# RMSNorm factors spread over the partitions by a repeated column times the identity, and at the second block of the second unit

### What does this kernel compute?

```python
def rmsnorm(x, gain):
    y = x * lax.rsqrt(jnp.mean(x * x, axis=-1, keepdims=True) + EPS)
    return y * gain

h = x + 0.5 * swiglu(rmsnorm(x, ffn1_norm), w1, w3, w2)
proj = rmsnorm(h, mix_norm) @ w_in            # q, k, v, gates, SSD inputs
...                                           # retention; SSD with rmsnorm(ys, ssd_norm)
h = h + concat(ret_out, ssd_out) @ w_out
att = attention(rmsnorm(h, x_norm) @ w_xq, keys and values of rmsnorm(mem, mem_norm))
h = h + att @ w_xo
h = h + 0.5 * swiglu(rmsnorm(h, ffn2_norm), w1, w3, w2)
y = rmsnorm(h, final_norm)
```

### What was edited?

Before, VectorE multiplies the identity by the reciprocals into a matrix of up to 128 x 640 (`diag`, kept in the space of `sq`), and TensorE multiplies a matrix of ones by it. After, that multiplication is gone: TensorE takes one column of reciprocals, repeated 128 times by a stride of zero, as its weights and the identity as what moves. Both give the same spread factors. In the stages that follow mix, x and ffn2 the spread moves from behind the fifth block of the second unit to behind its second block. In the stage of ffn1 the column sums move from behind the fifth block of the second unit to its end, right ahead of the spread, which stays there.

```diff
--- before.py
+++ after.py
@@ -234,7 +234,6 @@
         sq_sum = sb("sq_sum", [P, T])
         rstd = sb("rstd", [P, T])
         row_std = sb("row_std", [P, 2, TOKT + MT + 1])
-        diag = sq[:, :, :].rearrange("p a c -> p (a c)")[:, 0:TOKT * P].rearrange("p (t c) -> p t c", t=TOKT)
         ident, ones = (square[:, i * P:(i + 1) * P] for i in range(2))
         inv_d, inv_512, eps = (square[:, 2 * P + i:2 * P + i + 1] for i in range(3))
         fold = square[:, 2 * P + 8:2 * P + 8 + LOW]
@@ -406,7 +405,7 @@
         sq_added = sem("sq_added")
         rows_done = sem("rows_done")
         row_std_done = sem("row_std_done")
-        diag_done = sem("diag_done")
+        inv_made = sem("inv_made")
         spread_done = sem("spread_done")
         rstd_done = sem("rstd_done")
         xf_done = sem("xf_done")
@@ -487,7 +486,7 @@
                 for a in range(width // n):
                     cut = slice(a * n, (a + 1) * n)
                     mm = three(ps[:, (b + a) * BANK:(b + a) * BANK + n], w_h, w_l, m_h[:, cut], m_l[:, cut], s, e)
-                if within and kk == blocks // 2:
+                if within and kk == 1:
                     within()
             return mm
 
@@ -510,9 +509,9 @@
                                           i * (RING // per_tile // 2) + (stage.freed + tile // 2))
                     tile_products(j, blocks, b, operand, (j % per_tile) * blocks, first, last, width,
                                   (ready, ready0) if tile == 0 else None,
-                                  (lambda: (norm_rows_pe(norm, inv_d) if norm == "ffn1" else norm_spread_pe(norm)))
-                                  if norm and j == 1 else None).then_inc(unit_done, 1)
-                    if norm and norm != "ffn1" and j == 0:
+                                  (lambda: norm_spread_pe(norm)) if norm and norm != "ffn1" and j == 1 else None
+                                  ).then_inc(unit_done, 1)
+                    if norm and j == int(norm == "ffn1"):
                         norm_rows_pe(norm, inv_d)
                     if norm == "ffn1" and j == 1:
                         norm_spread_pe(norm)
@@ -581,21 +580,20 @@
             nc.scalar.wait_ge(rows_done, NORM_AT[name] + 1)
             nc.scalar.activation(root, bank(6, n), ACT.Sqrt, bias=eps).then_inc(row_std_done, 1)
 
-        def norm_diag_dve(name):
+        def norm_inv_dve(name):
             root, inv, n = row_parts(name)
-            r = NORM_AT[name]
-            nc.vector.wait_ge(row_std_done, r + 1)
-            nc.vector.reciprocal(inv, root).then_inc(diag_done, 1)
-            nc.vector.wait_ge(diag_done, 2 * r + 1)
-            nc.vector.tensor_tensor(diag[:, 0:n, :], ident.unsqueeze(1).to_broadcast([P, n, P]),
-                                    inv.unsqueeze(2).to_broadcast([P, n, P]),
-                                    ALU.mult).then_inc(diag_done, 1)
+            nc.vector.wait_ge(row_std_done, NORM_AT[name] + 1)
+            nc.vector.reciprocal(inv, root).then_inc(inv_made, 1)
+
+        def spread_column(out, inv, columns):
+
+            return nc.tensor.matmul(out, inv.to_broadcast([P, P]), ident[:, columns], start=True, stop=True)
 
         def norm_spread_pe(name, b=4):
-            nc.tensor.wait_ge(diag_done, 2 * NORM_AT[name] + 2)
+            _, inv, _ = row_parts(name)
+            nc.tensor.wait_ge(inv_made, NORM_AT[name] + 1)
             for t, (_, n, to) in enumerate(row_tiles(NORM_COLS[name])):
-                mm = nc.tensor.matmul(ps[:, b * BANK + to:b * BANK + to + n], ones, diag[:, t, 0:n],
-                                      start=True, stop=True)
+                mm = spread_column(ps[:, b * BANK + to:b * BANK + to + n], inv[:, t:t + 1], slice(0, n))
             mm.then_inc(spread_done, 1)
 
         def norm_rstd_act(name, b=4):
@@ -626,7 +624,7 @@
             norm_rstd_act(name)
 
         def norm_of_h_dve(name):
-            norm_diag_dve(name)
+            norm_inv_dve(name)
             nc.vector.wait_ge(rstd_done, NORM_AT[name] + 1)
 
         def h_tile_act(name, n, i=None):
@@ -2097,7 +2095,7 @@
             put(11, "dve", lambda: gated_add_dve(4))
             put(12, "pe", lambda: norm_rows_pe("ssd", inv_512))
             put(12, "act", lambda: norm_rows_act("ssd"))
-            put(12, "dve", lambda: norm_diag_dve("ssd"))
+            put(12, "dve", lambda: norm_inv_dve("ssd"))
             put(13, "pe", lambda: norm_spread_pe("ssd", 6))
             put(13, "act", lambda: norm_rstd_act("ssd", 6))
             put(14, "act", lambda: mem_v_act(0))
@@ -2157,7 +2155,7 @@
         def xkv_dve():
             for k in range(8):
                 gained_lo("mem", k, mem_t[:, k, :], m_tile(x_hi, k), m_tile(x_lo, k), SPLIT0["mem"] + k + 1)
-            norm_diag_dve("mem")
+            norm_inv_dve("mem")
             ssd_b_dve(NCH - 1)
             nc.vector.wait_ge(rstd_done, NORM_AT["mem"] + 1)
             steps = slots("dve")
```

### What did one profiled run look like?

The page is one execution under the profiler, slowest core; times in us unless marked ns, Lnnn a source line. Parts: engine busy times, 40 slices in busy tenths (PEclk is TensorE's granted clock), DMA queues, the critical chain, the costliest instruction groups (busy, mean ns, idle before and its releaser), DMA issues.

```text
span 1236.1 us, 23510 instructions
## 1 busy us (share of the span) xinstructions
PE 1199.6 (97%) x9699; PEld 1146.0 (93%) x9699; DVE 794.7 (64%) x1246; ACT 519.3 (42%) x848; POOL 124.2 (10%) x154
## 2 busy tenths in 40 slices
PE   7999999999999999999888999999999999999997
PEld 7999999999999979999766999679999999999997
DVE  6888888863336618765787542445679888893332
ACT  6445444552223223264864421433435554562221
POOL 0012111000001000043310010200011111100000
PEclk9999999999999999999999999999999999999999
DMA  4388777343323312221575446812168777633322
GB/s 161 110 203 207 182 184 181 98 125 94 90 84 126 104 54 69 69 99 64 185 248 177 135 172 222 324 35 88 66 170 196 186 182 182 165 98 104 94 77 69
DMA packets 64212, 169.47 MB, mean 137 GB/s; under 512 B 7232, under 2 KB 9472, under 8 KB 61680
## 3 DMA queue, kind: packets, MB, share of 16 engines
q1 hardware_dynamic: 47424, 118.22, 30.5%
q0 software_dynamic: 16144, 49.29, 16.3%
q10 hardware_dynamic: 544, 0.53, 0.1%
HBM read 158.96 MB, written 9.06 MB: 136 GB/s over the span
## 4 chain that ended last, share of the span: by engine, by line
PE 86%; DVE 6%; ACT 3%; DMA 3%; issue 2%; SPq 0%; POOL 0%; DVEq 0%; ACTq 0%
PE ps L472 26%; PE ps L473 26%; PE ps L474 26%; DMA raw<-in_w_up 2%; PE ps L2350 1%; PE ps L2288 1%; DVE w_lo L435 1%; ACT w_hi L425 1%; ACT x_hi L613 1%; PE ps L2251 1%; PE ps L1498 1%; PE ps L597 0%; PE ps L2442 0%; DVE sq_sum L552 0%; DMA raw<-in_w_xv 0%
## 5 line engine op out<-in xcount | busy, mean ns | idle before, releaser
L472 PE MATMUL ps<-xs_lo,w_hi 128*128 128x260 f32 x1008 | 284.8, 283 | 5.2 <-DVE xs_lo L766 3.0
L473 PE MATMUL ps<-xs_hi,w_lo 128*128 128x260 f32 x1008 | 285.5, 283 | 0.0
L474 PE MATMUL ps<-xs_hi,w_hi 128*128 128x260 f32 x1008 | 284.9, 283 | 0.0
L435 DVE TENSOR_TENSOR w_lo<-raw,w_hi 128x1024 fp32r<-128x1024 f32 (+1 forms) x132 | 157.5, 1194 | 153.4 <-ACT w_hi L425 147.2
L474 PE MATMUL ps<-x_hi,w_hi 128*128 128x260 f32 (+1 forms) x896 | 253.6, 283 | 0.0
L473 PE MATMUL ps<-x_hi,w_lo 128*128 128x260 f32 (+1 forms) x896 | 253.3, 283 | 0.0
L472 PE MATMUL ps<-x_lo,w_hi 128*128 128x260 f32 (+1 forms) x832 | 241.8, 291 | 6.9 <-DVE x_lo L618 2.3
L425 ACT ACTIVATE w_hi<-raw 128x1024 fp32r<-128x1024 f32 (+1 forms) x128 | 130.8, 1026 | 208.4 <-PE ps L474 169.9
L708 ACT ACTIVATE w_hi<-raw 128x512 fp32r<-128x512 f32 x234 | 139.3, 626 | 170.2 <-DVE raw L727 135.0
L472 PE MATMUL ps<-gu_lo,w_hi 128*128 128x260 f32 x704 | 199.0, 283 | 1.6 <-DVE join L839 1.6
L472 PEld LDWEIGHTS ps<-xs_lo,w_hi 128*128 128x128 f32 x1008 | 190.0, 188 | 6.1 <-DVE xs_lo L766 3.4
(11 more groups left out here) (373 smaller groups left out, 1767.1 us busy)
## 6 DMA issues: line engine op xcount, KB each, us to landing
raw<-in_w_up SPq DMA_DIRECT2D x162, 256.0 KB, 3.5
raw<-in_w_down SPq DMA_DIRECT2D x32, 512.0 KB, 3.6
raw<-in_w_up POOLq DMA_DIRECT2D x54, 256.0 KB, 5.5
cache<-in_cache POOLq DMA_DIRECT2D x11, 1024.0 KB, 9.2
raw<-in_w_up SPq DMA_DIRECT2D x16, 512.0 KB, 3.5
raw<-in_w_down SPq DMA_DIRECT2D x16, 384.0 KB, 3.1
v_early<-in_cache POOLq DMA_DIRECT2D x5, 1024.0 KB, 9.8
z<-in_w_up SPq DMA_DIRECT2D x18, 256.0 KB, 2.8
```

The costliest lines, as they stand in the source:

```text
L435: nc.vector.tensor_tensor(w_lo_t[j][:, 0:cols], w_raw[j % RAW][:, 0:cols], f32(w_hi_t[j][:, 0:cols]), ALU.subtract).then_inc(w_lo, 1)
L472: nc.tensor.matmul(out, w_h, m_l, start=start, stop=False)
L473: nc.tensor.matmul(out, w_l, m_h, start=False, stop=False)
L474: return nc.tensor.matmul(out, w_h, m_h, start=False, stop=stop)
```

### What were the times without the change?

| | before |
|---|---|
| time, median of 3 runs (lowest to highest) | 1240.49 us (1239.48 to 1240.67) |
| profiled execution, time / span | 1237.87 us / 1236.1 us |
| granted TensorE clock, mean | 0.996 |
| TensorE (PE) busy, instructions | 1199.6 us, 97%, 9699 |
| VectorE (DVE) busy, instructions | 794.7 us, 64%, 1246 |
| ScalarE (ACT) busy, instructions | 519.3 us, 42%, 848 |
| chain that ended last, by engine | PE 86%, DVE 6%, ACT 3%, DMA 3%, issue 2% |

### What happened to the run time?

About level: a run takes 0.2% less time than it did.

The kernel after takes 1237.3 us (median of 20 runs, 1235.28 to 1241.26) against 1240.51 us for the kernel before in the same comparison. The ratio is 0.998 with a 95% interval of 0.9973 to 0.9988, so the change takes off 2.5 us (1.5 to 3.3). The ratios leave out three executions that took far longer than the rest of their kernel: one of before here (1318.78 us) and, further down, one of mix alone (2378.9 us) and one of the form alone (2061.3 us). A single profile shows little of that: the profiled execution of after took 1239.44 us, 2.1 us over its median, and that of before 1237.87 us, 2.6 us under its own.

The account below looks back on a forecast made before the run. TensorE was taken to bound the kernel nearly throughout (busy 97% of the span). Gains of 2.3 (ffn1), 2.0 (mix) and 0.6 (mem, ssd) less 0.7 us (ffn2) made 4.2 us: 1236.3 us, between 1233.3 and 1239.2.

Parts of the forecast that it names:

- mix: Norm mix: spread three blocks earlier ends nearly all of TensorE's 2.1 us wait for the rotary read-out; 2.0 us gained.
- ffn2: Norm ffn2: reciprocal ends after the second block, so TensorE newly waits 0.6 to 0.7 us; counted as 0.7 us lost.
- ffn1: Norm ffn1: three blocks fill the wait for the sums, third unit starts 2.9 us earlier; 2.3 us counted.
- the 0.6 us set aside for the clock: Norm ffn1: 2.3 us counted of 2.9 us gained, since two new waits there may lower TensorE's clock.
- The rival in the forecast: ffn1's idle time lowers the clock, mix meets another wait, ffn2's stall stays: 1241.2 us; chance 0.20 for within 0.2%.
- mem and ssd: Norms mem and ssd: 1.4 us of waits for the multiplied identity; 0.6 us counted, as one may only shift a wait.

Follow-up runs that it names:

- mix alone: Against the kernel before: only the norm mix changed, its spread in the new form and behind the second block of the second unit; 1236.46 us against 1240.28, ratio 0.9973.
- the form alone: Kernel before with only the spread's new form, in all norms, every place as before; 1237.53 us, ratio 0.9967; once more 1238.33 us against 1240.28, ratio 0.9983.

### Why was the prediction right in direction and range, and wrong in its largest term?

The forecast was 1236.3 us, 4.2 us off. The measured median of 1237.3 us lies in its range, and the gain by the ratio is 2.5 us (1.5 to 3.3). Two things gave more than they were counted for, mix and the new form of the spread, and covered for the largest term of the sum, ffn1, which brought nothing; that the total came as near as it did owes something to luck.

Each timed execution has its span and its mean granted clock on record. Span times clock is, as an estimate, the span at full clock (half of a wait that lies in a half-clock stretch is counted as clock); the rest of the span is what the clock took. Means in us, with standard errors:

| kernel | executions | span at full clock | taken by the clock |
|---|---|---|---|
| before (three other comparisons) | 71 | 1229.7 +- 0.1 | 8.9 +- 0.2 |
| after | 20 | 1225.4 +- 0.3 | 10.4 +- 0.4 |
| after with ffn1 put back | 6 | 1227.0 +- 0.5 | 8.2 +- 0.3 |
| after with ffn1's waits filled by seven products | 10 | 1229.1 +- 0.5 | 8.0 +- 0.4 |
| before with mix changed | 11 | 1226.9 +- 0.3 | 8.3 +- 0.5 |
| before with the new form in all six norms, twice | 10, 11 | 1229.4 +- 0.5, 1229.0 +- 0.4 | 6.6 +- 0.6, 7.6 +- 0.3 |

So the waits that the change ends are worth 4.3 us, close to the 4.8 us of the forecast before it set 0.6 us aside for the clock, and the clock takes back 1.4 us.

**The main cause: mix, the norm ahead of the mixer.** The forecast said that the spread of the norm mix (the products that bring its factors to all partitions), moved three blocks earlier, ends TensorE's wait of 2.1 us for the rotary read-out of the first unit, and counted 2.0 us. It does. In the trace that wait is gone, and the kernel's lag on the trace before shrinks by 2.16 us at that place (third unit from 391.14 to 392.24 us, while everything ahead of it came 3.26 us later in that execution). With the change in mix alone the kernel took 1236.46 us against 1240.28, 3.3 us off (2.0 to 4.6); with mix alone put back, the change gained 1.1 us (-0.2 to 2.5). It was also right that the reciprocal would be there in time: it ended at 385.86 us, 0.85 us ahead of the spread. More than 2.1 us can come off because the old wait sometimes lowers the clock as well: of seven profiles of kernels that have it, three granted 0.83 from 390 to 400 us, and none of the four without it did.

**The step that failed: ffn1.** The forecast said that the column sums, moved behind the second unit, have their wait filled with three blocks of products, and counted 2.3 us: 2.9 us of waits less 0.6 us for the clock. The first link held: the wait for the sums fell from 2.47 to 0.33 us and the third unit began at 26.06 instead of 28.21 us. Nothing of it reached the end: with ffn1 alone put back, the change gained 4.5 us (2.7 to 6.2), where it gains 2.5 (1.5 to 3.3) as it is; the intervals overlap, so ffn1 gave nothing, and probably cost something, up to some 2 us. The executions in the table tell why: with the sums moved the span at full clock is 1.6 us shorter, and the clock takes 2.2 us more. The failed step is the 0.6 us set aside for the clock, and behind it that no later wait was counted.

- The clock. What had been one wait ahead of three blocks of products became a chain on TensorE: column sums (1.25 us), a wait of 0.65, the spread, a wait of 1.58. The spread already ran at half speed (2.30 us against 1.18), and the half clock held until 32 us (0.60 granted from 20 to 30 us, 0.89 from 30 to 40, where before has 0.83 and 1.00). From the third unit to the end of the plain products, a lead of 2.15 us became a lag of 0.62, which is 2.8 us where the forecast had set aside 0.6; in the other profile with the sums moved and the waits not filled (mix put back) it was 2.6 us. At one and the same product, behind the first tiles of the other scheme named below, these two profiles stand 3.3 and 1.6 us later than the profile before, the one with the waits filled 1.2 us earlier, and the seven further ones with the sums in the old place between 0.6 us earlier and 1.4 us later. The Trainium skill, "TensorE: Matmul & The Clock Gate", section "Part 1: The HAM clock gate (the "warmup" mystery)", describes a gate with two levels that follows how busy TensorE has been of late; the spacings of 0.12 and 0.22 us in these traces agree.
- The weights of the Strassen tiles. Behind its plain units the SwiGLU makes its last tiles by seven products instead of eight, whose weights are sums of quarters made by DMA and on VectorE. With seven small products put into the two waits the clock stayed at 1.00 from 20 to 40 us and the third unit began at 25.08 us, yet the kernel took 1238.95 us, a gain of 2.4 us (0.9 to 3.7), no better than the change: by the table the clock takes 2.3 us less than in the kernel after, and waits take 3.7 us more. In its profile, of an execution 1.5 us over its median, TensorE stood 3.27 us at the first Strassen tile, behind VectorE, whose sum waited 4.44 us for a DMA; this and the clock behind it took 2.0 of 3.1 us. Most of the rest went at the Strassen tiles of the second SwiGLU, with a wait of 4.31 us at 927 us behind VectorE, which had waited 7.57 us for a DMA. In the kernel after the same limit shows at the second of the first SwiGLU's Strassen tiles: a wait of 3.83 us, against 1.39 and 1.17 us at the two tiles before. In all three profiles with the sums of ffn1 moved, the granted clock fell between 60 and 90 us, for another 1.5 us or so; in none of the eight with them in the old place did it.

The rival in the forecast named the first of these, but held that no gain at all would be left, at 1241.2 us; it came true for ffn1 alone.

**mem and ssd: 0.6 us counted, 1.0 in the trace.** The forecast counted 0.6 us of the 1.4 us that TensorE waited there for the multiplied identity. The trace shows 0.44 and 0.61 us. With the new form of the spread (one column of reciprocals, repeated, times the identity) in these two norms alone the kernel gained 0.6 us (-0.9 to 2.2), and with it in the four others nothing (-1.4 to 1.5), as there the multiplied identity had been ready long before. With the form in all six norms, however, two comparisons gave 4.1 us (2.7 to 5.5) and 2.1 us (1.0 to 3.2). No trace shows a place for more than 1.1 us of this. The rest is clock: set against the executions of before in the same comparison (1229.6 and 1229.8 us at full clock, 9.4 and 8.9 us taken by the clock), the span at full clock is only 0.2 and 0.8 us shorter, and the clock took 2.9 and 1.3 us less. Why it took less stays open.

**ffn2: right.** The forecast set 0.7 us for the new wait at the second block, where the reciprocal comes later, behind the load of ScalarE's table (1.28 us). The reciprocal ended at 873.43 us and the spread began at 873.49; the trace falls 0.7 us behind there, and gets nothing back. The norm x, moved in the same way, changed nothing (the third unit of its stage starts 0.02 us later than before).

The parts add up at full clock: 2.8 us (mix alone) and 0.2 to 0.8 (form alone) less 0.7 (ffn2) make 2.3 to 2.9 us, and the change without its part on ffn1 shows 2.6, each against before in its own comparison. By the ratios they fit only with the lower value of the form (3.3 and 2.1 less 0.7 make 4.7 us, against 4.5 measured); with the higher one they would make 6.7.

### What carries over to other kernels?

Before a filled wait is counted as a gain, follow the engine to the next places where it waits for data that come at their own pace; here these were 35 us later, at the first tile of another scheme whose weights are summed by DMA, and in one profile 900 us later, at the same tiles of the second SwiGLU. Moving small steps of a chain next to each other makes idle time on TensorE even when each wait is short, and what the clock then takes (here 2.6 and 2.8 us in two profiles) can be more than the waits. Where each execution has its span and its mean clock on record, the two can be told apart without a further run. Moving a step earlier pays where its result is what ends a wait (mix), and costs where its input is not there yet (ffn2): both can be read from the trace before.

### What did the runs show of the hardware?

The half-clock stretches follow waits, but not surely: a wait of 2.1 us at mix was followed by a granted clock of 0.83 over the next 10 us in three of seven profiles and by 1.00 in the other four. The length differs, too, where nothing was moved: behind the wait of 2.5 us for the column sums in their old place, seven profiles granted 0.83 from 20 to 30 us and one 0.66. Each stretch at mix cost 1.5 to 1.6 us, and the runs of one and the same kernel lie some 6 us apart (20 runs of after from 1235.28 to 1241.26 us), so that a single profile says less on a change of 0.2% than the timed runs do.

A column of reciprocals repeated by a stride of zero as TensorE's weights took no longer than a plain matrix: the spread of mix took 1.18 us in the new form, as the spread of ffn1 had taken in the old form at the same clock.
